# A Conv FFN whose up and down products alternate in three chunks, with the down products by Strassen's scheme

**Profiler page.** How to read it: one execution, slowest core, us unless ns; L and a number is a source line. 1 busy time by engine, 2 the same in 40 slices (tenths; PEclk the granted TensorE clock), 3 DMA queues, 4 the chain that set the end, 5 groups by cost and what they waited for, 6 DMA issues and landing times.

```text
span 2937.1 us, 40238 instructions
## 1 busy us (share of the span) xinstructions
PE 2919.6 (99%) x14312; PEld 2388.5 (81%) x14312; DVE 1309.0 (45%) x2190; ACT 1288.6 (44%) x2017; POOL 1322.3 (45%) x743
## 2 busy tenths in 40 slices
PE   9999999999999999999999999999999999999999
PEld 7888888888878888888888877778888887888887
DVE  5657534221063667434222076654554138455510
ACT  4556545322253556444223265554444228444421
POOL 4454355444434554455444443444444443444443
PEclk9999999999999999999999999999999999999999
DMA  4222232323322232333333322212333322233333
GB/s 145 73 87 80 81 122 92 99 94 100 108 86 87 73 98 68 94 115 106 94 99 101 108 80 71 61 56 94 98 95 98 95 94 94 93 100 93 100 104 90
DMA packets 77275, 273.37 MB, mean 93 GB/s; under 512 B 8776, under 2 KB 9416, under 8 KB 77152
## 3 DMA queue, kind: packets, MB, share of 16 engines
q1 hardware_dynamic: 74112, 266.05, 29.0%
q10 hardware_dynamic: 3040, 5.64, 0.6%
HBM read 269.55 MB, written 2.10 MB: 92 GB/s over the span
## 4 chain that ended last, share of the span: by engine, by line
PE 93%; DVE 2%; ACT 2%; POOL 1%; issue 1%; DMA 0%; SPq 0%; DVEq 0%; ACTq 0%; POOLq 0%
PE ps L822 25%; PE ps L824 25%; PE ps L823 25%; PE ps L1122 2%; PE ps L1153 2%; PE ps L1100 2%; PE ps L1375 2%; PE ps L1381 1%; PE ps L1376 1%; PE ps L1226 1%; PE ps L1232 1%; PE ps L1227 1%; ACT WHI L1534 1%; PE ps L1095 1%; PE ps L1097 0%
## 5 line engine op out<-in xcount | busy, mean ns | idle before, releaser
L2894 POOL TENSOR_TENSOR WLO<-WRAW,WHI 128x1024 fp32r<-128x1024 f32 x393 | 949.8, 2419 | 1158.5 <-ACT WHI L1534 1158.2
L822 PE MATMUL ps<-HH,WHI 128*128 128x512 f32 x2144 | 842.1, 393 | 2.4 <-POOL WLO L2894 0.9
L824 PE MATMUL ps<-HH,WLO 128*128 128x512 f32 x2144 | 834.8, 389 | 0.0
L823 PE MATMUL ps<-HL,WHI 128*128 128x512 f32 x2144 | 834.4, 389 | 0.0
L1534 ACT ACTIVATE WHI<-WRAW 128x1024 fp32r<-128x1024 f32 x467 | 490.6, 1051 | 281.6 <-DMA WRAW<-wall 280.8
L822 PEld LDWEIGHTS ps<-HH,WHI 128*128 128x128 f32 x2144 | 402.5, 188 | 91.2 <-issue 5.3
L824 PEld LDWEIGHTS ps<-HH,WLO 128*128 128x128 f32 x2144 | 402.4, 188 | 84.7
L823 PEld LDWEIGHTS ps<-HL,WHI 128*128 128x128 f32 x2144 | 402.7, 188 | 81.1
L2746 DVE SCALAR_TENSOR_TENSOR ps<-U,COLS,ps 128x512 f32<-128x512 f32 x192 | 145.0, 755 | 122.6 <-ACT ps L1993 108.5
L2228 DVE TENSOR_TENSOR ACC<-ACC,SQ 128x512 f32<-128x512 f32 x78 | 68.4, 877 | 280.5 <-ACT SQ L1819 271.1
L2980 POOL TENSOR_SCALAR SG<-SG,RS 128x512 f32<-128x512 f32 (+3 forms) x104 | 109.9, 1067 | 141.1 <-DVE RS L2508 141.1
(11 more groups left out here) (422 smaller groups left out, 4805.4 us busy)
## 6 DMA issues: line engine op xcount, KB each, us to landing
WRAW<-wall SPq DMA_DIRECT2D x502, 512.0 KB, 3.5
y<-X ACTq DMA_DIRECT2D x8, 256.0 KB, 4.0
X<-xin SPq DMA_DIRECT2D x3, 512.0 KB, 7.9
DFT<-dft ACTq DMA_DIRECT2D x4, 258.0 KB, 4.3
PT_IN<-pin ACTq DMA_DIRECT2D x2, 512.0 KB, 3.7
DIL<-dil ACTq DMA_DIRECT2D x1, 768.0 KB, 4.6
X<-xin SPq DMA_DIRECT2D x2, 256.0 KB, 4.7
COLS<-cols ACTq DMA_DIRECT2D x1, 290.5 KB, 5.3
```

What stands on the lines that cost most here:

```text
L822: pe.matmul(out_, WHI[w_at], x_hi, start=first, stop=False)
L823: pe.matmul(out_, WHI[w_at], x_lo, start=False, stop=False)
L824: return pe.matmul(out_, WLO[w_at], x_hi, start=False, stop=last)
L2894: pool.tensor_tensor(WLO[:, s, :], whole, WHI[:, s, :].bitcast(F32), ALU.subtract).then_inc(wt_lo, 1)
```

**Old kernel.**

- time, median of 3 runs (lowest to highest): 2938.49 us (2938.44 to 2938.96)
- span of the profiled execution: 2937.1 us
- TensorE (PE) busy: 2919.6 us, 99%
- VectorE, ScalarE, GpSimd busy: 1309.0, 1288.6, 1322.3 us
- products from F2H and F2L, two layers: 3 x 384, of 512 columns
- POOL low part of a unit, 128 x 1024: mean 2419 ns
- DVE low part of a unit, 128 x 1024: mean 1200 ns
- DVE, one operand in PSUM: 128 x 512; 128 x 258: mean 691 ns; median 428 ns
- ACT copy of a unit, 128 x 1024: mean 1051 ns
- load of a unit, from issue to landing: median 3.5 us
- granted TensorE clock in the stages below: 1.00 of 2.4 GHz

**Task.**

```python
FFN_DIM_2 = 3 * D_MODEL
def conv_ffn(x, w_up, conv_w, conv_b, w_down):
    u = causal_depthwise_conv(x @ w_up.astype(x.dtype), conv_w, conv_b)   # taps: 3
    g, val = jnp.split(u, [FFN_DIM_2], axis=-1)
    return (jax.nn.gelu(g) * val) @ w_down.astype(x.dtype)
def second_block(x, ...):
    h = x
    for layer in range(DEPTH):                                            # 2
        h = h + (attention mixer if layer is even, recurrent mixer if odd)
        h = h + conv_ffn(rms_norm_2(h, ffn_norm[layer]), ffn_w_up[layer], ffn_conv_w[layer],
                         ffn_conv_b[layer], ffn_w_down[layer])
    return h
```

**Change tried.** The FFN's 12 repetitions are divided into three chunks of four. After the four repetitions of a chunk its eight product tiles go into the down product at once, and the partial sums are added to X. Output tiles are taken in pairs, FFN tiles in pairs and tokens in two halves of 256, so that a block product is 2 x 2 by 2 x 2; by Strassen's scheme (in Winograd's form) it takes seven products with 256 columns, each of them three fp32r products, in place of eight. DVE makes the weight sums S1, S2, S4 (S3 is written in place over A21) and the mixed operands T1 to T4. ACT and POOL split the sums as they split the weights. The seven products go to eight halves of four PSUM banks, and after a pair's last unit ACT copies one half and DVE makes seven steps (`pair_added`) that recombine them into two tiles of X. The last pair of output tiles of the last chunk is done by plain products. There are as many units as before, 24 for the down products of an FFN: 22 paired and 2 plain. The loops over these stages are written out in full where they were hardware loops.

```diff
+CHUNKS = ((0, 4), (4, 4), (8, 4))
+HALF = SEQ // 2
+EXTRA = 4
+PAIR_STEPS = 7
+A21, A11, A12, A22 = range(4)
+S1, S2, S4 = range(3)
+B11, B12, B21, B22, T1, T3, T2, T4 = range(8)
+PRODUCTS = ((0, "slot", A11, B11), (2, "slot", A12, B21), (4, "slot", A22, T4), (6, "slot", A21, T3),
+            (5, "extra", S1, T1), (1, "extra", S2, T2), (3, "extra", S4, B22))
...
+def pair_order(pairs, blocks):
+    first = [(p, b) for b in range(blocks) for p in range(2)]
+    return first + [(p, b) for p in range(2, pairs) for b in range(blocks)]
...
     def conv_ffn(l):
-        for n in range(FT2):
-            product("ffn_w_up_2", l, DM, n * P)
-            product("ffn_w_up_2", l, DM, FFN2 + n * P)
-        for n in range(DT):
-            product("ffn_w_down_2", l, FFN2, n * P)
+        for k0, m in CHUNKS:
+            last = 2 * (k0 + m) == FT2
+            for n in range(2 * k0, 2 * (k0 + m)):
+                product("ffn_w_up_2", l, DM, n * P)
+                product("ffn_w_up_2", l, DM, FFN2 + n * P)
+            for p, b in pair_order(DT // 2 - last, m // 2):
+                u.append(("ffn_w_down_2 paired", l, k0 + 2 * b, 2, 2 * p * P, 2 * P))
+            if last:
+                for n in range(DT - 2, DT):
+                    u.append(("ffn_w_down_2", l, 2 * k0 * P, 2 * m * P, n * P, P))
...
-        add("conv_ffn", FT2 // 2, 4, 4, {"conv_begun": 4, "conv_tap_added": 8, "gate_ready": 2, "product_ready": 2, "operand_hi_ready": 2, "operand_ready": 2}, l=l, op=op, norm=n)
-        if gain:
-            residual("F2", FT2, gain)
+        for k0, m in CHUNKS:
+            last = 2 * (k0 + m) == FT2
+            up = add("conv_ffn", m, 4, 4, {"conv_begun": 4, "conv_tap_added": 8, "gate_ready": 2, "product_ready": 2, "operand_hi_ready": 3, "operand_ready": 3, "mixed": 3},
+                     l=l, op=op, norm=n if k0 == 0 else None, t=2 * k0)
+            pairs = DT // 2 - last
+            per = {"first_copied": pairs, "pair_step": PAIR_STEPS * pairs}
+            if last:
+                per |= {"tail_added": 2}
+            if last and gain:
+                add("zero", per={"sum_cleared": 1})
+                per |= {"operand_hi_ready": DT, "operand_ready": DT, "square_ready": DT, "square_added": DT}
+            add("down", 1, pairs * m // 2 + 2 * last, 8, per, made=up, heads=pairs, last=last, gain=gain)
...
-        F2H, F2L = work("F2H", [P, FT2, SEQ], 0, F32R), work("F2L", [P, FT2, SEQ], 48, F32R)
+        FTH, FTL = work("FTH", [P, 16, SEQ], 0, F32R), work("FTL", [P, 16, SEQ], 32, F32R)
+        XRAW, XLO, XHI = work("XRAW", [P, EXTRA, 3 * 2 * P], 64), work("XLO", [P, EXTRA, 3 * 2 * P], 64, F32R), work("XHI", [P, EXTRA, 3 * 2 * P], 76, F32R)
...
+        def ended_at(st, j):
+            if not 0 <= j < st.heads * blocks_of(st):
+                return None
+            p, b = order_of(st)[j]
+            return p if b == blocks_of(st) - 1 else None
+        def pair_bank(p, b):
+            return 4 * (p % 2) + b
+        def sum_of(e, i):
+            return XRAW[:, e, i * 2 * P:(i + 1) * 2 * P]
...
+            def down(st):
+                up, blocks = st.made, blocks_of(st)
+                if st.at("pair_step", 0) > 0:
+                    pe.wait_ge(S["pair_step"], st.at("pair_step", 0))
+                for j, (p, b) in enumerate(order_of(st)):
+                    if b == 0 and p == 0:
+                        for k in range(4):
+                            pe.wait_ge(bank_free[st.bank(k)], st.use(k))
+                    if b == 0 and p == 1:
+                        pe.wait_ge(S["product_ready"], up.at("product_ready", 2, up.reps - 1))
+                    if b == 0 and p >= 2:
+                        pe.wait_ge(S["pair_step"], st.at("pair_step", PAIR_STEPS * (p - 1)))
+                    weights(st.unit(j))
+                    s, e = st.unit(j) % SLOTS, PAIRED[st.unit(j)] % EXTRA
+                    for i in range(2):
+                        k = 2 * b + i
+                        if p == 0:
+                            pe.wait_ge(S["operand_ready"], up.at("operand_ready", 3, k))
+                        for h, home, block_, x in PRODUCTS:
+                            at = slice((2 * block_ + i) * P, (2 * block_ + i + 1) * P)
+                            w_hi, w_lo = (WHI[:, s, at], WLO[:, s, at]) if home == "slot" else (XHI[:, e, at], XLO[:, e, at])
+                            row, cols_ = 4 * k + x // 2, slice(x % 2 * HALF, (x % 2 + 1) * HALF)
+                            o = ps[pair_bank(p, h // 2)][:, h % 2 * HALF:(h % 2 + 1) * HALF]
+                            first = k == 0 and h in (0, 2, 4, 6)
+                            last = k == 2 * blocks - 1 and h in (1, 3, 5, 6)
+                            pe.matmul(o, w_hi, FTH[:, row, cols_], start=first, stop=False, skip_group_check=True)
+                            pe.matmul(o, w_hi, FTL[:, row, cols_], start=False, stop=False, skip_group_check=True)
+                            mm = pe.matmul(o, w_lo, FTH[:, row, cols_], start=False, stop=last, skip_group_check=True)
+                    mm.then_inc(unit_used, 1)
+                if st.last:
+                    down_tail(st, len(order_of(st)))
+            def down_tail(st, j0):
+                pe.wait_ge(S["pair_step"], st.at("pair_step", 2 * PAIR_STEPS))
+                for n in range(2):
+                    weights(st.unit(j0 + n))
+                    s, kt = st.unit(j0 + n) % SLOTS, 2 * st.made.reps
+                    for i in range(kt):
+                        row = 4 * (i // 2) + i % 2
+                        mm = three(ps[4 + n][:, :], (slice(None), s, slice(i * P, i * P + P)), FTH[:, row, :], FTL[:, row, :], i == 0, i == kt - 1)
+                    mm.then_inc(unit_used, 1)
...
+            def split_paired(n):
+                s, q = n % SLOTS, PAIRED[n]
+                act.wait_ge(raw[s], 16 * (n // SLOTS + 1))
+                act.wait_ge(weights_summed, 4 * q + 2)
+                act.activation(WHI[:, s, :], WRAW[:, s, :], ACT.Copy).then_inc(slot_hi, 1)
+                act.wait_ge(weights_summed, 4 * q + 4)
+                act.activation(XHI[:, q % EXTRA, :], XRAW[:, q % EXTRA, :], ACT.Copy).then_inc(wt_hi, 1)
...
-                repeat(act, st, body, 1)
+                            act.activation(FTH[:, 4 * r + j // 2, :], SG[:, j, :], ACT.Copy).then_inc(S["operand_hi_ready"], 1)
+                    act.wait_ge(S["mixed"], st.at("mixed", 3, r))
+                    act.activation(mixed_rows(r)[0], TM[:, :, :], ACT.Copy).then_inc(S["operand_hi_ready"], 1)
+                repeat(act, st, body, st.reps)
...
+            def down(st):
+                for j in range(st.units):
+                    split_of(st, j)
+                    if st.last and ended_at(st, j - 1) is not None:
+                        for t in range(2):
+                            finished(st, 2 * ended_at(st, j - 1) + t)
+                    if st.last and j == st.units - 1:
+                        finished(st, DT - 2)
+                    p = ended_at(st, j)
+                    if p is not None:
+                        act.wait_ge(unit_used, st.unit(j) + 1)
+                        if p:
+                            act.wait_ge(S["pair_step"], st.at("pair_step", PAIR_STEPS * p))
+                        act.activation(TM[:, 0, 0:HALF], ps[pair_bank(p, 0)][:, 0:HALF], ACT.Copy).then_inc(S["first_copied"], 1)
+                if st.last:
+                    finished(st, DT - 1)
+            def finished(st, t):
+                if t < DT - 2:
+                    act.wait_ge(S["pair_step"], st.at("pair_step", PAIR_STEPS * (t // 2 + 1)))
+                else:
+                    act.wait_ge(S["tail_added"], st.at("tail_added", t - DT + 3))
+                if st.gain:
+                    act.activation(HH[:, t, :], X[:, t, :], ACT.Copy, scale=col(st.gain, t)).then_inc(S["operand_hi_ready"], 1)
+                    act.wait_ge(S["square_added"], st.at("square_added", t - 1))
+                    act.activation(SQ[:, t % 2, :], X[:, t, :], ACT.Square).then_inc(S["square_ready"], 1)
+                if STEPS[-1].made is st:
+                    act.dma_start(out_[t], X[:, t, :]).then_inc(S["output_stored"], 16)
...
+                        c = st.t + r * 2 + j // 2 + (FT2 if j % 2 else 0)
+                        sums_of(st, j, r)
                         dve.wait_ge(unit_used, st.unit(j, r) + 1)
                         scaled(st, j, r, U[:, j, 2:2 + SEQ])
                         conv(st, j, r, conv_ps[j][:, :], lambda m: col(f"ffn_conv_w_2{st.l}_{m}", c), 3)
...
                             dve.wait_ge(S["conv_tap_added"], st.at("conv_tap_added", 2 * j + 2, r))
                             dve.wait_ge(S["gate_ready"], st.at("gate_ready", 1 + j // 2, r))
                             dve.tensor_tensor(SG[:, j, :], conv_ps[j][:, :], SG[:, j - 1, :], ALU.mult).then_inc(S["product_ready"], 1)
```

(145 more changed lines are left out.)

**Forecast.** The prediction took TensorE to bound the kernel where the change acts. It summed 2938.5 - 17.6 (cheaper products) + 4 (third pair) + 1 (end of first FFN) = 2926 us, range 2919 to 2934 us.

**After the run.** Change in run time: +3.8%.

The changed kernel took 3049.73 us, the median of 4 runs (3046.32 to 3050.7), against 2938.47 us before: a ratio of 1.0375 with a 95% interval of 1.036 to 1.039. It is 111 us slower.

The account below looks back on a forecast made before the run.

Parts of the forecast that it names:

- A block of 21 products with 256 columns costs 2.52 us, not 2.72; minus 17.6 us: TensorE, paired down products: starts 0.120 us apart instead of 0.227; 0.20 us saved per block, 88 blocks, minus 17.6 us.
- The four weight sums cost VectorE 1.6 us per unit, which fits: VectorE, paired down units: S1 to S4 take about 1.6 us per unit, estimated from 1.2 us for 1024 elements.
- Operands at the change from up to down are on time: Where up turns into down: last product ready about 4.3 us after its unit, with 5.04 us allowed; no added wait.
- The wait at the third pair is 0.7 us, six times: Third output pair of each chunk: weights and recombination need 5.6 to 5.9 us against 5.04; plus 4 us in all.
- The crowded end of the first FFN adds about 1 us: End of the first FFN: VectorE finishes three tiles within one unit, which adds about 1 us.
- The rival that was named: Paired units: load, sums, ACT and POOL run late, 0.5 us each for 44, giving back 22 us; slower, chance 0.06.
- the other two waits: Third pair of each chunk, plus 4 us, and the crowded end of the first FFN, plus about 1 us.

**Why the prediction was wrong.**

Forecast was 2926 us, 12.5 us faster; measured were 3049.73 us, 111 us slower. The main cause is that VectorE is late: the weight sums stand in its queue ahead of the evictions for which TensorE waits, and GpSimd's subtractions hold them up. With the weight sums alone taken out the kernel took 2941.77 us; with all of VectorE's work in place, but GpSimd's low parts of the paired weights cut to 16 columns, it took 2975.57 us (one execution each). So of the 111 us, the sums at their own length bring 34 us (2941.8 to 2975.6) and GpSimd's full-length work beside VectorE's 74 us (2975.6 to 3049.7). That cut takes GpSimd's own time away as well, but TensorE's waits on GpSimd's weights were 2.3 us in the changed kernel and 2.2 us before, so the 74 us came through VectorE. Its busy time fell by 101.6 us with the cut: 74.0 us in the weight sums, and nearly all of the rest in the mixed operands and the last two steps of the recombination, which also have both inputs in SBUF. The last 3 us, by which the kernel without sums is still slower than before, are within the spread of the kernel before (2938.0 to 2941.48 us on that chip); with the mixed operands left out as well it took 2943.75 us, the median of 10.

In time of TensorE, by the profiles: 99.6 us more idle, of which 67.1 us at the start of the six down stages (11.2 us each) and 33.7 us at the third pair of output tiles; and 11.8 us more busy. The latter is a gain and a loss in one. Without the sums busy time was 2904.7 us, 14.9 us under the 2919.6 us of before; in the changed kernel it was 2931.4 us, 26.7 us more for the same number of products, since the granted clock is 0.50 behind each of the 12 long waits. That is 2.2 us for each.

Step by step:

- **A block of 21 products with 256 columns costs 2.52 us, not 2.72; minus 17.6 us.** Right in size. The products start 0.120 us apart in the new kernel too wherever TensorE is not cold:

```profile
2110.40 0.28 PE L1393 MATMUL ps<-FTH,WHI 128*128 128x256 f32 x1
...
2111.60 0.28 PE L1394 MATMUL ps<-FTL,WHI 128*128 128x256 f32 x1
```

  Ten steps in 1.20 us; and TensorE's busy time fell by 14.9 us once nothing was late.
- **The four weight sums cost VectorE 1.6 us per unit, which fits.** This step failed. Alone they do take 0.42 us each, but the mean of the 44 sets was 159.4 / 44 = 3.6 us. The estimate started from 1.2 us for 1024 elements, which is what that operation takes when nothing holds it, and did not ask what GpSimd does at the same time, though GpSimd was reckoned at 4.2 us of every 5.04. The trace of before had the answer. The 90 VectorE low parts of 1024 elements had a mean of 1250 ns (the table of before says 1200) and the slowest took 2305 ns. VectorE's sum of two SBUF tiles of 512 elements, L2228, had a median of 692 ns and a mean of 877 ns, as 10 of its 78 took 1.3 to 2.5 us, and each of the 10 ended 0.55 us behind the end of a GpSimd operation:

```profile
L2228 DVE TENSOR_TENSOR ACC<-ACC,SQ x78: 676/692/2465, 22.5 to 2542.3; 128x512 f32<-128x512 f32 x78
```

- **Operands at the change from up to down are on time.** The prediction compared the time at which the last product is ready with the time of one down unit, and that held. The wait is for another event: the first down product needs four PSUM banks at once, one of which VectorE frees only by evicting the last up unit, and the three sets of sums for the first three down units stand ahead of the last three evictions. This wait was in the diff (`bank_free` for k in range(4)) and was not in the sum. It was 11.2 us in each chunk, 5.8 us with GpSimd cut short, and 1.1 us without any sums.
- **The wait at the third pair is 0.7 us, six times.** Right place, size missed: 4.4 to 5.1 us in the first two chunks of each FFN and 7.7 and 6.8 us in the third, 33.7 us in all. It too comes through GpSimd. With no sums at all it was still 1.6 us, and the last two steps of the recombination, priced at up to 0.69 us each, took 1.35 and 2.31 us beside GpSimd's low parts; with all the sums in place and GpSimd cut short there was no such wait.
- **The crowded end of the first FFN adds about 1 us.** Small, as forecast. TensorE waited 0.3 us there for the sum of squares in the changed kernel, and 2.0 us in the one without weight sums.
- **TensorE's clock** did not appear in the prediction. Against the kernel without sums it cost 26.7 us.
- **The rival that was named**, weights late by way of GpSimd at 0.5 us for each unit, was not what happened; VectorE, at 54% busy over the span, was the engine that was late. (The 2943 us given for it left out the 5 us that the forecast added for the other two waits; with them it is 2948 us.)

Without the sums, the 1.1 and 1.6 us at six places each make 16.1 us, and they cancel the 14.9 us that the products save. The chunks with plain products cost 7.3 us. So sums that cost nothing would not by themselves have made this kernel faster. But the 1.6 us are no floor of the layout, since they went away with GpSimd's long operations. Whether the scheme gains once GpSimd's subtractions are out of the way as well, or the banks are handed over otherwise, was not tried.

**What to carry to other kernels.**

Where an engine that is half idle stands between two stages, follow the last item of its queue across the change, with each operation that the change puts ahead of it: a share of 45% busy over the span told nothing about those few microseconds. When work with both inputs in SBUF is added to VectorE, look for what GpSimd runs beside it, and price an operation that starts behind GpSimd's at the rest of GpSimd's plus its own; that holds for work already there too, as the recombination's last steps show. The scheme saved TensorE 2.5 us per chunk (14.9 / 6), and a bank wait of 1.1 us takes nearly half of that even without sums; count the hand-overs before the products, and a long one costs clock besides.

**What the runs showed of the hardware.**

A VectorE operation with two SBUF inputs that starts while GpSimd runs a subtraction of two SBUF tiles stands still until that one ends: 0.42 us became up to 2.66 us, and the 48 stretched sums ended 0.28 to 0.29 us behind GpSimd's end. In the kernel before, 10 such operations of 512 elements ended 0.55 us behind it. Ten sums of the changed kernel that began 0.12 to 0.16 us ahead of GpSimd's operation took their usual 0.41 to 0.42 us, and GpSimd's operation took up to 2.57 us in place of 2.4, so the one that starts first runs on. The 27 evictions of 512 elements, with one input in PSUM, that began during such a subtraction stayed at 0.68 to 0.69 us. The wait is shown as the duration of the VectorE operation, not as idle time before it, which is why VectorE reads as busy for 10 of the 11 us that TensorE waited. In the Trainium skill, the page "SBUF — State Buffer", section "SBUF: two separate sides", states it as an exclusive lock: a VectorE operation with two SBUF inputs and a GpSimd operation that reads SBUF exclude each other for the whole instruction. The traces agree, and the run with GpSimd cut short is the test of it.

TensorE's granted clock was 0.50 for over 3 us behind a rest of 11.2 us and back at 1.00 some 5 us after it. In the run without sums, whose waits at these two places were 1.1 and 1.6 us, the mean over the span was 0.999.
